# Reciprocal row sums spread by GpSimd and transposed, and the router's prefix sum in four products, in a two-block transformer kernel

## The chip, the cores and the metric

The kernel runs on one core of a Trainium2 chip. The metric is the device time of one execution in microseconds; three executions of the kernel before were timed.

The names of the engines: PE is TensorE (matrix products; PEld is its weight load, which is the loading of the stationary operand), DVE is VectorE, ACT is ScalarE, POOL is GpSimd, SP is SyncE, which here issues the loads of weights.

## The reference

The program is a chain of two transformer blocks with two layers each, on 512 tokens of width 1024, in 32-bit floating point. What matters here:

- Block 1, each layer: a mixer with two attentions over 512 keys (grouped-query with 8 heads of 64, and latent attention with 8 heads), a cross-attention to 256 memory tokens (4 heads of 128), and a mixture of 16 experts in which each expert picks its 64 best tokens.
- Block 2, each layer: among others a neighbourhood attention and a differential attention (4 heads each) over the tokens and 256 context tokens.

Every attention is a softmax swept over blocks of 128 queries:

```
s = jnp.einsum('bqkgd,btkd->bkgqt', qblk, k).astype(jnp.float32) * scale
p = jax.nn.softmax(s, axis=-1).astype(v.dtype)
return jnp.einsum('bkgqt,btkd->bqkgd', p, v)
```

The router:

```
affinity = jax.nn.softmax((h @ w_router).astype(jnp.float32), axis=-1)
gate, idx = lax.top_k(jnp.swapaxes(affinity, 1, 2), cap)
x_in = jax.vmap(lambda hb, ib: hb[ib])(h, idx)
```

## The kernel before

Each engine has its own program, written out in one order; they meet through four step counters (`tensor_step`, `vector_step`, `scalar_step`, `pool_step`). `done(keys)` counts a step and names what it ends, and `eng.wait_ge(*after(key))` waits for it. There is no scheduler: the order of the calls in each engine's function is the order of work. Activations lie transposed, with features on the partitions and tokens along the columns.

An attention goes through its heads in pairs and its 512 queries in four blocks of 128; the two heads of a pair and one block are a unit pair. For each pair TensorE makes the scores (`score`), VectorE takes the row maxima (`tops`), ScalarE the exponentials with their row sums (`exps`, into a column of the ring `RS`), TensorE transposes them (`turn`), ScalarE and VectorE copy that out of PSUM, and TensorE multiplies with the values (`values`), so that the output of a pair of heads is 128 feature rows (64 for each head) by 512 queries. `attend_blocks` holds this order, with turns one block and values two blocks behind the scores.

After the fourth block of a pair of heads the output is scaled. The row sums stand as a column for each block and head: queries on the partitions. The output has queries along the columns. VectorE takes the reciprocal (`shares` of VectorE, line 2460, key `rs`) of the 128x8 numbers in `RS`. TensorE turns them (`shares`, line 977, key `rb`): for each block and head a product whose stationary operand is one column of `RS`, repeated 64 times, and whose moving operand is the identity, which gives the reciprocals along the columns of 64 rows. ScalarE copies this from PSUM to the buffer `RB` (`shares`, line 1746, key `rbc`), and VectorE multiplies the output with it (`out_scaled`, lines 2465 to 2470), which frees `RB`. Each stage has one `RB`. In memory attention a unit is one head, `heads` is 1, and the column is repeated 128 times.

There are 36 such outputs: in each layer of block 1 four of grouped-query (`og`), four of latent (`om`) and four of memory attention (`ox`); in block 2 two of neighbourhood (`on`) and two of differential attention (`od`) in each layer, and in its layer 0 two each for the context (`onc`, `odc`, with two query blocks instead of four).

GpSimd works on the side: rotary products (lines 3190 and 3227), sums of squares for norms (`add_square`, line 3200), low parts of numbers split in two, some DMA loads. It runs in its own order too, and waits at each step.

The router picks tokens by their rank. VectorE finds each expert's 64 best (lines 2677 and 2679), which gives a 0/1 matrix `MK` of 512 tokens by 16 experts, as four blocks of 128 tokens. TensorE counts, for each token, the chosen tokens before it (key `pos`, lines 1228 to 1234): for block c, one product with a strictly triangular matrix `before` and c products with a matrix of ones, 10 products of 128x16. VectorE makes one-hot rows from the counts (line 2698), and TensorE gathers the experts' tokens with them (`gather`). Then the experts' weights stream in, 1 MB at a time through eight buffers.

Almost all products and transpositions are issued by two one-line helpers, `mm` (line 854) and `tr` (line 855): these two lines stand for TensorE in the profile.

Of the kernel before, what the change touches and what calls it, by code (L numbers as in the profile page):

```python
# [31 lines left out]
P = 128  # L32
# [3 lines left out]
TB = T // P  # L36
# [175 lines left out]
class Steps:  # L212
# [9 lines left out]
    def after(self, key):  # L222

        sem, value = self.known[key] if self.known is not None else ("tensor_step", 1)
        return self.sems[sem], value
# [61 lines left out]
def build(nc, A, known):  # L287

    ctx = ExitStack()
    with ctx:  # L290
# [501 lines left out]
        def _(eng):  # L792
# [184 lines left out]
            def shares(okey, S, nq, heads):  # L977

                eng.wait_ge(*after(("rs", okey)))
                o = take_bank(("rb", okey))  # L980
                r = S["RS"].get(okey)
                rows = P // heads
                for q in range(nq):
                    for h in range(heads):
                        i = mm(o[rows * h:rows * h + rows, q * P:(q + 1) * P], r[:, q * heads + h:q * heads + h + 1].broadcast_to([P, rows]), mat("ident"))
                i.then_inc(*done(("out", ("rb", okey)), S["RS"].free(okey)))

# [20 lines left out]
            for l in range(L):  # L1008
# [220 lines left out]
                if PB.former:  # L1229
                    eng.wait_ge(*after(PB.former))  # L1230
                for c in range(TB):
                    for b in range(c + 1):
                        i = mm(o[:, c * EXPERTS:(c + 1) * EXPERTS], mat("before" if b == c else "one"), S["MK"][:, b, :], b == 0, b == c)
                i.then_inc(*done(("out", ("pos", l))))
# [447 lines left out]
        def _(eng):  # L1682
# [63 lines left out]
            def shares(okey, S, nq):  # L1746
                b = S["RB"].take(okey)
                if S["RB"].former:
                    eng.wait_ge(*after(S["RB"].former))
                copy(b[:, 0:nq * P], ("rb", okey), PB.get(("rb", okey))[:, 0:nq * P], ("rbc", okey))  # L1750
# [1428 lines left out]
        def _(eng):  # L3179
# [5 lines left out]
            def cosine(key, rkey, S, tab_c, rows=P, ring="QR"):  # L3185
# [5 lines left out]
                eng.wait_ge(pool_step, done.count)  # L3191

            def add_square(S, tag, n, k):

# [21 lines left out]
            for l in range(L):  # L3216
# [5 lines left out]
                for t in range(5):  # L3222
                    cosine(("qn", l, t), ("g", l, t), S, S["TAB"][:, 0, :], ring="QN")
                for h in range(HQ):
                    q = S["QM"].get((l, h))[64:96, :]
                    eng.wait_ge(*after(("qr", l, h)))
                    eng.tensor_tensor(q, q, S["TAB"][64:96, 2, :], MUL).then_inc(*done(("qc", l, h)))
                    eng.wait_ge(pool_step, done.count)
                    if h == 2:

                        eng.wait_ge(*after(("out", ("S", ("g", l, 3, TB - 1, 1)))))
                        eng.dma_start(B["mem", l]["MR"], A["mem"].rearrange("(k p) t -> p k t", p=P)).then_inc(small[("mem", l)], 16)
                    if h == 4:
                        add_squares(S, [(("og", l), T)])
                add_squares(S, [(("mn", l), CT)])
                add_squares(S, [(("mem", l), T)])
# [22 lines left out]
            for l in range(L):  # L3259
# [16 lines left out]
                for n, u in enumerate(units("n", l, range(2), TB)):  # L3276
# [7 lines left out]
                    if n == 4 * TB * l + 3:  # L3284
# [6 lines left out]
                        for i, at in enumerate(VALUE_AT):  # L3291
                            eng.dma_start(S["V"][:, i, :], by_place[at:at + 16]).then_inc(value_windows, 16)
                        st.put(("vw", l), ("value_windows", 16 * len(VALUE_AT) * (l + 1)))
                for other in meet(("df", l)):
                    eng.wait_ge(*other)
# [3 lines left out]
                for j in range(2):  # L3299
# [6 lines left out]
                    eng.wait_ge(pool_step, done.count)  # L3306
                    eng.tensor_tensor(S["QL"][:, j, 0:n], S["Q"][:, j, 0:n], S["QH"][:, j, 0:n], SUB).then_inc(*done(("dql", l, j)))
                if l == 0:
                    for k in range(1, KD - 1):
# [86 lines left out]
```

## Time and profile before

| | |
|---|---|
| median of three runs | 3004.63 us (3003.12 to 3005.75) |
| span of the profiled execution, first to last instruction | 3003.8 us |
| its own time | not recorded beside the span; the median of the runs is 0.8 us above the span |
| mean granted TensorE clock | 0.977 of full speed |
| busy: TensorE, VectorE, ScalarE, GpSimd | 2816.4, 1422.1, 1129.1, 238.4 us |
| chain that ended last, shares of the span | TensorE 82%, VectorE 7%, DMA 4%, ScalarE 4%, GpSimd 2% |

How to read it: busy times of the engines overlap. A busy share near the whole span doesn't say that each stage is bound by that engine, so stages are looked at one by one. The granted clock is the part of full speed (2.4 GHz) at which TensorE was let run; 0.5 is 1.2 GHz.

### The profile page before, as it was taken

How to read it: one execution, taken by the hardware profiler on the slowest of the kernel's cores; microseconds unless marked ns; L12 is line 12 of the kernel's file. 1: busy time of each engine (PE TensorE's matmuls, PEld its weight loads, DVE VectorE, ACT ScalarE, POOL GpSimd, SP SyncE). 2: the span in 40 equal slices, each digit the busy share in tenths (PEclk: the TensorE clock that was granted, in tenths of full speed). 3: DMA queues.
4: the chain of work that ended last, by engine and by line, in shares of the span. 5: the costliest groups of instructions: out<-in, count | busy, mean ns of one | idle time of the engine just before them, and what ended most of it. 6: DMA issues, size and time to landing. Idle time of an engine off the chain costs nothing.

```text
span 3003.8 us, 40104 instructions
## 1 busy us (share of the span) xinstructions
PE 2816.4 (94%) x16212; PEld 2094.2 (70%) x16212; DVE 1422.1 (47%) x2150; ACT 1129.1 (38%) x1920; POOL 238.4 (8%) x229
## 2 busy tenths in 40 slices
PE   7999979989999979999999789999999999799998
PEld 5657854536658745447877578888888787578886
DVE  6665532237666333244555763333334654753444
ACT  4664431124665321135233652222222542643332
POOL 0011020000011110001011010000001111000001
PEclk9999989999999989999999899999999999999999
DMA  4011249981002259993435122223320234222220
GB/s 157 29 43 59 86 173 415 415 366 64 29 29 100 100 237 418 414 395 127 144 115 153 40 76 113 112 114 128 124 84 16 88 122 130 81 84 99 98 99 28
DMA packets 67909, 428.28 MB, mean 143 GB/s; under 512 B 7968, under 2 KB 8352, under 8 KB 20368
## 3 DMA queue, kind: packets, MB, share of 16 engines
q1 hardware_dynamic: 62144, 407.96, 35.6%
q0 software_dynamic: 4432, 15.67, 1.6%
q8 instruction: 131, 2.15, 0.3%
q10 hardware_dynamic: 1152, 2.10, 0.2%
q14 instruction: 50, 0.41, 0.0%
HBM read 416.78 MB, written 8.91 MB: 142 GB/s over the span
## 4 chain that ended last, share of the span: by engine, by line
PE 82%; DVE 7%; DMA 4%; ACT 4%; issue 2%; POOL 2%; SPq 0%; DVEq 0%; ACTq 0%; POOLq 0%
PE banks L854 78%; PE banks L855 4%; DMA weight<-in_w_up 3%; ACT arena L1685 3%; DVE arena L2390 3%; POOL arena L3200 2%; DVE arena L3046 1%; DVE arena L2679 0%; DVE weight_part L2494 0%; DMA block_tokens_high<-df_stage 0%; DVE arena L2677 0%; DMA weight<-in_ada_w 0%; ACT weight_part L1685 0%; DVE x L2390 0%; POOL block_tokens_low L3214 0%
## 5 line engine op out<-in xcount | busy, mean ns | idle before, releaser
L1685 ACT ACTIVATE arena<-banks 128x512 f32<-128x512 f32 (+2 forms) x513 | 281.2, 550 | 885.0 <-PE banks L854 779.4
L854 PE MATMUL banks<-weight,arena 128*64 128x512 f32 (+4 forms) x2136 | 429.1, 573 | 21.3 <-DMA weight<-in_w_up 9.2
L854 PE MATMUL banks<-hidden,weight_part 128*128 128x512 f32 (+1 forms) x2304 | 446.8, 355 | 0.0
L854 PEld LDWEIGHTS banks<-hidden,weight_part 128*128 128x128 f32 x2304 | 381.2, 189 | 70.4 <-issue 3.8
L854 PE MATMUL banks<-tokens_high,weight_part 128*128 128x512 f32 (+1 forms) x1536 | 409.0, 357 | 10.0 <-ACT tokens_high L1685 10.0
L2494 DVE TENSOR_TENSOR weight_part<-weight,weight_part 128x2048 fp32r<-128x2048 f32 x124 | 285.8, 2308 | 194.8 <-ACT weight_part L1685 194.7
L1685 ACT ACTIVATE weight_part<-weight 128x2048 fp32r<-128x2048 f32 x124 | 236.4, 1908 | 349.7 <-PE banks L854 336.4
L854 PEld LDWEIGHTS banks<-weight,arena 128*64 128x64 f32 (+2 forms) x2136 | 150.9, 135 | 255.4 <-issue 233.8
L854 PEld LDWEIGHTS banks<-tokens_high,weight_part 128*128 128x128 f32 x1536 | 273.9, 190 | 62.5 <-DVE arena L2390 16.0
L3200 POOL TENSOR_TENSOR arena<-arena 128x512 f32<-128x512 f32 (+1 forms) x89 | 116.0, 1303 | 1974.3 <-ACT arena L1685 1707.4
L854 PE MATMUL banks<-tokens_low,weight_part 128*128 128x512 f32 (+1 forms) x768 | 264.7, 354 | 0.0
L2390 DVE SCALAR_TENSOR_TENSOR x<-banks,arena,x 128x512 f32<-128x512 f32 x192 | 142.6, 749 | 188.3 <-PE banks L854 187.5
L854 PE MATMUL banks<-arena 128*64 128x128 f32 (+3 forms) x2048 | 220.6, 311 | 7.9 <-DVE arena L2453 2.8
L1685 ACT ACTIVATE arena<-banks,arena 128x512 f32<-128x512 f32 (+2 forms) x264 | 182.2, 695 | 84.3 <-DVE arena L3046 51.3
L855 PE MATMUL banks<-mats,arena 128*128 128x128 f32 (+1 forms) x1112 | 169.0, 286 | 42.9 <-DVE arena L2682 21.1
L3150 DVE TENSOR_TENSOR hidden<-arena,hidden 128x768 fp32r<-128x768 f32 (+1 forms) x64 | 52.8, 826 | 306.6 <-ACT hidden L1685 306.6
L855 PEld LDWEIGHTS banks<-mats,arena 128*128 128x128 f32 (+1 forms) x1112 | 129.7, 145 | 97.5 <-issue 47.1
L854 PEld LDWEIGHTS banks<-arena 128*64 128x64 f32 (+2 forms) x2048 | 145.5, 150 | 56.0 <-issue 34.6
L854 PE MATMUL banks<-block_tokens_high,weight_part 128*128 128x512 f32 (+1 forms) x640 | 166.7, 357 | 4.4 <-ACT block_tokens_high L1685 2.6
L2390 DVE SCALAR_TENSOR_TENSOR arena<-arena 128x512 f32<-128x512 f32 (+5 forms) x228 | 121.4, 544 | 87.5 <-ACT arena L1685 81.0
L1685 ACT ACTIVATE arena<-arena 128x512 f32<-128x512 f32 (+6 forms) x254 | 145.9, 591 | 43.4 <-DVE arena L3008 19.8
L2441 DVE TENSOR_REDUCE arena<-banks 128x1 f32<-128x512 f32 (+1 forms) x160 | 97.7, 633 | 131.8 <-PE banks L854 129.4
(216 smaller groups left out, 3879.6 us busy)
## 6 DMA issues: line engine op xcount, KB each, us to landing
weight<-in_w_gate SPq DMA_DIRECT2D x64, 1024.0 KB, 13.6
weight<-in_w_up SPq DMA_DIRECT2D x64, 1024.0 KB, 8.1
weight<-in_w_down SPq DMA_DIRECT2D x64, 1024.0 KB, 11.2
weight<-in_w_ff SPq DMA_DIRECT2D x64, 1024.0 KB, 4.8
weight<-in_ada_w SPq DMA_DIRECT2D x48, 1024.0 KB, 6.3
weight<-in_w_in SPq DMA_DIRECT2D x28, 1024.0 KB, 5.2
weight<-in_w_o SPq DMA_DIRECT2D x8, 1024.0 KB, 4.8
weight<-in_w_mem_kv SPq DMA_DIRECT2D x8, 1024.0 KB, 4.9
```

The source lines that it names most:

```text
L854: mm = lambda o, a, b, first=True, last=True: eng.matmul(o, a, b, start=first, stop=last, skip_group_check=True)
L855: tr = lambda o, a, rows=P: eng.transpose(o, a, mat("ident", rows, rows))
L1685: act = lambda o, i, f=ACT.Copy, **k: eng.activation(o, i, f, **k)
L2390: stt = lambda o, a, s, b, p, q: eng.scalar_tensor_tensor(out=o, in0=a, scalar=s, in1=b, op0=p, op1=q)
L2441: eng.tensor_reduce(s[:, 0:1], PB.get(("S", u))[:, 0:n], AX, MAX, negate=True).then_inc(*done(("nb", u)))
L2494: tt(low, raw_of(key), high, SUB).then_inc(*done(("split", key)))
L3046: eng.tensor_reduce(s[:, half:half + 1], PB.get_pair(key)[:, 0:T + CT if u[0] == "d" else CT], AX, MAX, negate=True).then_inc(*done(("nb", ...
L3150: tt(hid[:, 4 + m, 0:N], t[:, 0:N], hid[:, m, 0:N], SUB).then_inc(*done(("hid", l, s, m), S["RT"].free((l, s, m))))
L3200: eng.tensor_tensor(a, a, squares_of(tag, S).get((tag, k))[:, 0:n], ADD).then_inc(*done(squares_of(tag, S).free((tag, k)), *((("summed", t ...
```

## The change

In the places with two heads, GpSimd first writes the reciprocals out: `spread` waits for VectorE's reciprocal and copies each of the 128x8 numbers 64 times into `RB` (128x512). TensorE then transposes `RB`, one 128x128 transposition for each query block, instead of two products with the identity. ScalarE copies the result over `RB` as before, but no longer takes the buffer: GpSimd does. In memory attention (`heads == 1`) nothing is spread: the column repeated 128 times is transposed directly, four times as before, instead of multiplied. The `spread` calls are placed by hand in GpSimd's program. In the router the prefix sum becomes four products: the triangular matrix with all four blocks side by side (64 columns), and then, for each of the first three blocks, the matrix of ones with that block, repeated for all later blocks (48, 32 and 16 columns).

```
 def shares(okey, S, nq, heads):                       # TensorE
-    eng.wait_ge(*after(("rs", okey)))
+    eng.wait_ge(*after(("rs" if heads == 1 else "spread", okey)))
     o = take_bank(("rb", okey))
-    r = S["RS"].get(okey)
-    rows = P // heads
     for q in range(nq):
-        for h in range(heads):
-            i = mm(o[rows * h:rows * h + rows, q * P:(q + 1) * P], r[:, q * heads + h:q * heads + h + 1].broadcast_to([P, rows]), mat("ident"))
-    i.then_inc(*done(("out", ("rb", okey)), S["RS"].free(okey)))
+        i = tr(o[:, q * P:(q + 1) * P], S["RS"].get(okey)[:, q:q + 1].broadcast_to([P, P]) if heads == 1 else S["RB"].get(okey)[:, q * P:(q + 1) * P])
+    i.then_inc(*done(("out", ("rb", okey)), *((S["RS"].free(okey),) if heads == 1 else ())))
...
-    for c in range(TB):                               # TensorE, key pos
-        for b in range(c + 1):
-            i = mm(o[:, c * EXPERTS:(c + 1) * EXPERTS], mat("before" if b == c else "one"), S["MK"][:, b, :], b == 0, b == c)
+    mm(o[:, 0:TB * EXPERTS], mat("before"), S["MK"].rearrange("p c e -> p (c e)"), True, False)
+    for b in range(TB - 1):
+        later = TB - 1 - b
+        i = mm(o[:, (b + 1) * EXPERTS:TB * EXPERTS].rearrange("p (c e) -> p c e", c=later), mat("one"),
+               S["MK"][:, b:b + 1, :].broadcast_to([P, later, EXPERTS]), False, b == TB - 2)
...
 def shares(okey, S, nq):                              # ScalarE
-    b = S["RB"].take(okey)
-    if S["RB"].former:
-        eng.wait_ge(*after(S["RB"].former))
+    if okey[0] == "ox":
+        S["RB"].take(okey)
+        if S["RB"].former:
+            eng.wait_ge(*after(S["RB"].former))
+    b = S["RB"].get(okey)
     copy(b[:, 0:nq * P], ("rb", okey), PB.get(("rb", okey))[:, 0:nq * P], ("rbc", okey))
...
+def spread(okey, S, nq):                              # GpSimd
+    b = S["RB"].take(okey)
+    if S["RB"].former:
+        eng.wait_ge(*after(S["RB"].former))
+    eng.wait_ge(*after(("rs", okey)))
+    eng.tensor_copy(b[:, 0:nq * P].rearrange("p (a b) -> p a b", a=2 * nq),
+                    S["RS"].get(okey)[:, 0:2 * nq].unsqueeze(2).broadcast_to([P, 2 * nq, P // 2])).then_inc(*done(("spread", okey), S["RS"].free(okey)))
...
     for t in range(5):                                # GpSimd, first attentions
         cosine(("qn", l, t), ("g", l, t), S, S["TAB"][:, 0, :], ring="QN")
+    for j in range(2):
+        spread(("og", l, j), S, TB)
     for h in range(HQ):
...
+        if h in (0, 2):
+            spread(("og", l, 2 + h // 2), S, TB)
+        if h in (4, 6):
+            spread(("om", l, h // 2 - 2), S, TB)
         if h == 4:
             add_squares(S, [(("og", l), T)])
+    for j in range(2, 4):
+        spread(("om", l, j), S, TB)
...
+        if n == 4 * TB * l + 13:                      # GpSimd, bias loads of neighbourhood attention
+            spread(("on", l, 0), S, TB)
+    spread(("on", l, 1), S, TB)
+    for j in range(2 if l == 0 else 0):
+        spread(("onc", l, j), S, 2)
...
+    for j in range(2):                                # GpSimd, differential attention
+        spread(("od", l, j), S, TB)
+        if l == 0:
+            spread(("odc", l, j), S, 2)
```

On TensorE, one of the 28 places with two heads, here that of the first grouped-query output of layer 0; `arena` holds `RS` and `RB`, `mats` the identity, and the two rows on top are the values of the fourth block:

```order
 L854 MATMUL banks<-arena 64x128 [waits vector_step,scalar_step]
 L854 MATMUL banks<-arena 64x128 x7
-L854 MATMUL banks<-mats,arena 64x128 [waits vector_step]
-L854 MATMUL banks<-mats,arena 64x128 x7
+L855 MATMUL banks<-mats,arena 128x128 [waits vector_step,pool_step]
+L855 MATMUL banks<-mats,arena 128x128 x3
 L854 MATMUL banks<-weight,arena 128x512 [waits scalar_step]
 L854 MATMUL banks<-gqa_high 128x512 [waits scalar_step,vector_step]
```

Eight products have become four transpositions, and the wait has gained GpSimd's counter. On TensorE in the router, with the transposition of the mask ahead and the gather behind:

```order
 L855 MATMUL banks<-mats,arena 128x16 [waits vector_step,scalar_step]
 L855 MATMUL banks<-mats,arena 128x16 x3
-L854 MATMUL banks<-arena,mats 128x16 [waits vector_step]
-L854 MATMUL banks<-arena,mats 128x16 x9
+L854 MATMUL banks<-arena,mats 128x64 [waits vector_step]
+L854 MATMUL banks<-arena,mats 128x48
+L854 MATMUL banks<-arena,mats 128x32
+L854 MATMUL banks<-arena,mats 128x16
 L854 MATMUL banks<-one_hot,rows_high 128x256 [waits pool_step,vector_step,scalar_step]
 L854 MATMUL banks<-one_hot,rows_high 128x256 x3
```

Ten products have become four, of 160 columns in all in both forms. GpSimd's program for the first attentions of layer 0 before (line 3227 is the rotary product of a latent head, 3200 a sum of squares, here of the grouped-query outputs):

```order
11 L3190 TENSOR_TENSOR arena<-arena 128x512 [waits vector_step,pool_step] x4
12 L3227 TENSOR_TENSOR arena<-arena 32x512 [waits scalar_step,pool_step] x3
13 L3232 DMA arena<-in_mem 128x8x256 [waits tensor_step,pool_step]
14 L3227 TENSOR_TENSOR arena<-arena 32x512 [waits scalar_step]
15 L3227 TENSOR_TENSOR arena<-arena 32x512 [waits scalar_step,pool_step]
16 L3200 TENSOR_TENSOR arena<-arena 128x512 [waits scalar_step,pool_step] x3
17 L3227 TENSOR_TENSOR arena<-arena 32x512 [waits scalar_step,pool_step] x3
```

and in the changed kernel, where line 3200 is the copy of `spread`, 3239 the rotary product and 3210 the sum of squares:

```order
12 L3200 COPY arena<-arena 128x512 [waits vector_step,pool_step]
13 L3200 COPY arena<-arena 128x512 [waits vector_step]
14 L3239 TENSOR_TENSOR arena<-arena 32x512 [waits scalar_step]
15 L3200 COPY arena<-arena 128x512 [waits vector_step,pool_step]
16 L3239 TENSOR_TENSOR arena<-arena 32x512 [waits scalar_step]
17 L3239 TENSOR_TENSOR arena<-arena 32x512 [waits scalar_step,pool_step]
18 L3244 DMA arena<-in_mem 128x8x256 [waits tensor_step,pool_step]
19 L3200 COPY arena<-arena 128x512 [waits vector_step]
20 L3239 TENSOR_TENSOR arena<-arena 32x512 [waits scalar_step]
21 L3239 TENSOR_TENSOR arena<-arena 32x512 [waits scalar_step,pool_step]
22 L3200 COPY arena<-arena 128x512 [waits vector_step,pool_step]
23 L3210 TENSOR_TENSOR arena<-arena 128x512 [waits scalar_step]
```

Eight copies now stand between GpSimd's other steps there; the fifth is ahead of the sums of squares.

## Rows read from the trace of the kernel before

**Rows 1.** The page: span and instructions, busy time of each engine.

```profile
span 3003.8 us, 40104 instructions
PE 2816.4 (94%) x16212; PEld 2094.2 (70%) x16212; DVE 1422.1 (47%) x2150; ACT 1129.1 (38%) x1920; POOL 238.4 (8%) x229
```

**Rows 2.** Windows: stretch, its us, busy of PE, PEld, DVE, ACT, POOL, clock, DMA, GB/s.

```profile
98.00:235.00 137.00, 136.26 (x1036) 84.45 (x1033) 90.62 (x136) 88.71 (x197) 16.04 (x12) 1.00 0.08 31
...
1642.00:1732.00 90.00, 68.00 (x462) 50.35 (x463) 70.49 (x136) 60.45 (x131) 0.00 (x0) 0.81 0.28 78
```

**Rows 3.** Timeline, first grouped-query output, layer 0: start us, us, engine, line, what.

```profile
106.18 0.20 DVE L2460 RECIPROCAL arena<-arena 128x8 f32<-128x8 f32 x1
...
110.57 1.04 PE L854 MATMUL banks<-mats,arena 128*64 128x128 f32 x16
...
111.54 0.30 PEld L854 LDWEIGHTS banks<-weight,arena 128*128 128x128 f32 x2 [0.17 <-ACT arena L1685]
```

**Rows 4.** Timeline, four transpositions and the next work, neighbourhood attention, layer 0.

```profile
1538.44 0.66 PE L855 MATMUL banks<-mats,arena 128*128 128x128 f32 x4
...
1539.03 0.85 PEld L854 LDWEIGHTS banks<-arena 128*64 128x64 f32 x16 [0.17 <-issue]
```

**Rows 5.** Timeline of PE, a memory attention output, layer 0.

```profile
347.06 1.06 PE L854 MATMUL banks<-mats,arena 128*128 128x128 f32 x8
347.96 0.60 PE L854 MATMUL banks<-arena 128*128 128x256 f32 x2
```

**Rows 6.** Timeline, first context output of neighbourhood attention.

```profile
1559.67 0.18 DVE L2460 RECIPROCAL arena<-arena 128x4 f32<-128x4 f32 x1
...
1560.77 0.64 PE L854 MATMUL banks<-mats,arena 128*64 128x128 f32 x8
...
1561.34 0.66 PE L855 MATMUL banks<-mats,arena 128*128 128x128 f32 x4
```

**Rows 7.** Timeline, last latent-attention output, layer 0.

```profile
235.32 0.20 DVE L2460 RECIPROCAL arena<-arena 128x8 f32<-128x8 f32 x1 [0.93 <-ACT arena L1685]
...
237.74 1.07 PE L854 MATMUL banks<-mats,arena 128*64 128x128 f32 x16
```

**Rows 8.** Line 2460, all reciprocals: ns min/median/max, first and last start us, forms.

```profile
L2460 DVE RECIPROCAL arena<-arena x36: 165/194/203, 106.2 to 2606.1; 128x8 f32<-128x8 f32 x24, 128x4 f32<-128x4 f32 x12
```

**Rows 9.** Groups by form, POOL: busy us, mean ns of one, idle before.

```profile
L3200 POOL TENSOR_TENSOR arena<-arena 128x512 f32<-128x512 f32 x65 | 89.6, 1378 | 1874.7 <-ACT arena L1685 1609.3 <-PE banks L854 262.6
...
L3305 POOL CAST df_QH<-arena 128x512 fp32r<-128x512 f32 x2 | 1.2, 612 | 0.1
```

**Rows 10.** Timeline, around the fifth output of layer 0 and the sums of squares.

```profile
178.55 4.64 POOL L3200 TENSOR_TENSOR arena<-arena 128x512 f32<-128x512 f32 x3 [1.60 <-ACT arena L1685]
...
178.60 0.20 DVE L2460 RECIPROCAL arena<-arena 128x8 f32<-128x8 f32 x1
...
179.48 0.90 DVE L2564 TENSOR_TENSOR arena<-arena 32x512 f32<-32x512 f32 x1
180.41 1.64 DVE L2568 TENSOR_TENSOR arena<-arena 32x512 f32<-32x512 f32 x1
...
187.21 1.12 PE L854 MATMUL banks<-arena,mats 128*128 128x512 f32 x2
```

**Rows 11.** Timeline, router of layer 0: prefix sum and first products of the gather.

```profile
409.11 4.45 PE L854 MATMUL banks<-arena,mats 128*128 128x16 f32 x20 [0.39 <-DVE arena L2686]
...
415.93 1.19 PE L854 MATMUL banks<-one_hot,rows_high 128*128 128x256 f32 x4 [2.37 <-DVE one_hot L2698]
```

**Rows 12.** Windows around the router and the gather of both layers.

```profile
394.00:426.00 32.00, 17.73 (x108) 16.62 (x108) 18.45 (x40) 10.61 (x20) 9.84 (x8) 0.68 0.03 13
400.00:420.40 20.40, 9.49 (x45) 9.34 (x46) 13.51 (x30) 3.29 (x6) 4.53 (x4) 0.50 0.00 1
...
1074.80:1079.20 4.40, 4.34 (x20) 4.37 (x21) 3.56 (x6) 0.55 (x1) 0.00 (x0) 0.50 0.00 0
1079.30:1084.00 4.70, 4.70 (x41) 4.70 (x41) 0.00 (x0) 1.19 (x2) 0.00 (x0) 1.00 0.00 0
```

## Prediction

> **What bounds the kernel now.** I read the page first: one execution spans 3003.8 us and TensorE is busy for 94% of it [rows 1]. A busy TensorE can still wait behind others in one stage, so I then asked for windows over the stages that the change touches. From 98 to 235 us (layer 0's two first attentions, 32 blocks of two heads) TensorE is busy for 136.26 of 137 us at full granted clock, VectorE for 90.6 and ScalarE for 88.7: here the order of the products sets the time, and what TensorE no longer does comes off the end. From 1642 to 1732 us (differential attention, layer 0) it is busy for 68.0 of 90 at 0.81: there others set part of the pace [rows 2]. The timeline then shows single places where sums of softmax rows are turned.
>
> **What is removed, per place.** The kernel turns reciprocal row sums once for each output of an attention: 36 places. I measure a place from the start of its first product to the start of the next work on TensorE.
> - With two heads and four query blocks, 16 records (eight products of 64 columns, two records each) start at 110.57 and the next work at 111.54: 0.97 us, of which 0.17 is the wait of that next work [rows 3]. The new form is four transpositions of 128x128, one record each. The trace has that group in another place, with the same kind of wait behind it: 1538.44 to 1539.03, 0.59 us [rows 4]. So 0.38 us less. There are 16 such places in the first attentions of both layers, four in neighbourhood and four in differential attention.
> - With one head (memory attention, eight places), eight records of 128x128 take 347.06 to 347.96, 0.90 us [rows 5]; four transpositions of the stationary broadcast take 0.59 as above. 0.31 less.
> - With two query blocks (four places for the context), 1560.77 to 1561.34 is 0.57 us [rows 6]; two transpositions should save half of 0.38, 0.19.
>
> **What is added.** GpSimd writes each reciprocal 64 times into the buffer that ScalarE later overwrites, 128x512 numbers from 128x8, and TensorE waits for that. No such copy with a repeated source is in the trace. The nearest rows are GpSimd's own one-input cast of 128x512, 0.61 us, and its two-input sum of that size, 1.38 us in the mean and 1.55 where three of them ran beside VectorE [rows 9, 10]. I take 0.7, since one input is the nearer form, and keep 0.6 and 1.55 as bounds. The cover is the gap from the end of the reciprocal to the first product: 106.38 to 110.57, 4.2 us, in the first place [rows 3]; 235.52 to 237.74, 2.2 us, in the last of that stage [rows 7]. I went through all 36 reciprocals in this way [rows 8]; among the 24 places with four query blocks and two heads that 2.2 is the shortest gap. At 1.55 us plus 0.2, an allowance for two semaphores (0.17 is what such a step shows in [rows 4]), every one of them is covered. The one short gap is the first context place: 1559.85 to 1560.77, 0.92 us [rows 6], for a copy of half the size (0.4 to 0.8 by halving the bounds); at worst 0.1 us of waiting. So I cost the copy at nothing, and if that cover were gone it would cost its lateness 24 times.
>
> GpSimd works in order, so I also looked at what stands behind each new wait. In the first attentions the copy for the fifth output is put ahead of three sums of squares. Its reciprocal ends at 178.8; the sums ran from 178.55 to 183.2, so they end some 1 us later, and TensorE takes their result only at 187.21 [rows 10]. In neighbourhood attention two bias loads stand behind a copy; they belong to blocks that VectorE has not reached then, so they would wait in any case. The buffer's former user is the multiplication of the output before; that one is done long before. ScalarE no longer waits for it, and nothing is queued anew on VectorE or on SP's queue.
>
> **The router.** Prefix sums over 512 tokens are ten products of 128x16, 20 records, 409.11 to 413.56: 0.22 us each, and VectorE waits for the last [rows 11]. Layer 1 has the same ten. The four new products stream 64, 48, 32 and 16 columns, 160 in all as before, with eight records. So only what a record costs without its columns is saved, 12 times. Upper end: all of 0.22, 2.7 us a layer. Lower end: a record of 128 columns in [rows 5] takes 0.11 us at full clock, so 16 columns at half clock are 0.03, leaving 0.19 and 2.3 us. I take 2.6, 5.2 for both layers. It is on the path: VectorE, the one-hot rows and the gather (415.93) follow in turn [rows 11], and DMA traffic between 394 and 426 is 13 GB/s [rows 12], so the stream of expert weights waits for this stage and does not pace it.
>
> Part of that may be given back by the clock. It is 0.50 from 400 to 420.4 us, so the gather's first 4.5 us run at 1.2 GHz, where 20 records take 4.40 us; at 1.00 41 take 4.70 (layer 1's gather) [rows 12]. If the rise stays where it is while the gather starts 2.6 us sooner, those 2.6 us do the work of 1.4, and 1.2 us a layer is lost. In most phases the rise moves along; I take off 0.6 for both.
>
> **Sum.** 16 places x 0.38 = 6.1. Neighbourhood attention: 4 x 0.38 + 2 x 0.19 = 1.9. Differential attention, the same 1.9, counted half for the waits of [rows 2]: 1.0. Memory attention 8 x 0.31 = 2.5. Router 4.6. Together 16.1 us. The span of 3003.8 is that of the profiled execution; its whole time is not given, and the median of the runs, 3004.6, lies 0.8 above the span. I subtract from the median: 2988.5. Own range of this case: 12 us (router 2.3, nothing from differential attention, half from memory) to 20, so 2984.5 to 2993.
>
> **Rivals.**
> - The spread comes late (slower). TensorE would stop in front of the transpositions with the next block's score queued behind. Over the 24 places and the four half ones I subtract each gap from a copy of length c plus 0.2: 3 us of waiting at c = 3, 15 at c = 4, 25 at 4.5, 36 at 5. It decides at about 4.1 us, and at 5 the kernel would take 2988.5 + 36 = 3024. Against it: GpSimd's work of that size takes 0.6 to 1.55 [rows 9, 10]. For it: the repeated source has no row. 6 in 100.
> - The copies hold up VectorE (no change). VectorE's 32x512 sum took 1.64 us beside a GpSimd sum, where the one before it took 0.90 [rows 10]. If each of 28 copies kept VectorE for its 0.6 us and that reached TensorE each time, 17 us would be lost and the time would be about 3005. Against: VectorE has 46 us to spare of 137 in [rows 2]. 8 in 100. The Trainium skill, "SBUF — State Buffer", section "Who interferes with whom", states the rule: a VectorE instruction with two inputs in SBUF contends with a GpSimd instruction that reads SBUF, and the later one waits. By that rule, the trace agrees: 0.90 and 1.64 in the two rows.
> - The places lie under other work, and only the router counts (less gain): 4.6 and some 2 from the ends of the stages, about 2998. Against it stand the 136.26 of 137 us. 11 in 100.
>
> **Numbers.** Forecast case 0.71; over 20 us of gain 0.04; router only 0.11; held up 0.08; late 0.06. A measurement of this kernel can tell 0.2%, 6 us, from no change. Faster by more: 0.71 + 0.04 + 0.11 and a little of the held-up case, 0.87; within: 0.07; slower: 0.06. The range for eight in ten leaves out the slow cases and reaches up to the router-only one: 2983 to 2997.5.
>
> **What will show it.** In the changed profile: records of the 128x64 form gone, 136 more transpositions of 128x128, the step from first transposition to next work near 0.59 us with no idle time put down to GpSimd before it; GpSimd's copies of 128x512 near 0.7 us; eight records of the prefix sum in 1.8 us. A wait of TensorE for GpSimd, copies over 2 us, VectorE's sums longer beside them, or a gather that stays longer at 1.2 GHz would each make the prediction wrong.

## The result, and the profile after

The changed kernel takes 2986.38 us, the median of four runs, against 3005.19 us before; the ratio is 0.9936, with a 95% interval of 0.9922 to 0.9951. A second set of five runs, timed later beside other kernels, gave 2987.02 us against 3004.9 and 0.9941 (0.9929 to 0.9953). So the gain is 18.8 us in the first set and 17.9 in the second, and the first interval allows 14.7 to 23.4. The forecast was 2988.5 us, in a range of 2983.0 to 2997.5.

The first two lines of the page of the changed kernel answer to [rows 1].

```profile
span 2984.4 us, 39392 instructions
PE 2794.3 (94%) x15844; PEld 2073.2 (69%) x15844; DVE 1422.2 (48%) x2150; ACT 1127.9 (38%) x1920; POOL 259.1 (9%) x257
```

TensorE has 368 records less. That is the count of the plan: 12 in each of 24 places, 6 in each of 4, 4 in each of 8, and 24 in the two routers. It is busy for 22.1 us less and idle for 2.7 us more (span less busy: 190.1 against 187.4). GpSimd has 28 instructions more, VectorE and ScalarE none.

The timeline of the first grouped-query output, to be read beside [rows 3] (start, us, engine, line, what). Line numbers have moved: VectorE's 2460 is 2461 here, GpSimd's sum of squares 3200 is 3210, ScalarE's 1685 is 1684.

```profile
106.30 0.20 DVE L2461 RECIPROCAL arena<-arena 128x8 f32<-128x8 f32 x1
...
106.64 0.61 POOL L3200 COPY arena<-arena 128x512 f32<-128x512 f32 x1 [28.99 <-DVE arena L2461]
...
110.77 0.42 PEld L855 LDWEIGHTS banks<-mats,arena 128*128 128x128 f32 x4 [0.17 <-issue]
110.77 0.66 PE L855 MATMUL banks<-mats,arena 128*128 128x128 f32 x4
111.16 0.30 PEld L854 LDWEIGHTS banks<-weight,arena 128*128 128x128 f32 x2
...
111.27 1.02 PE L854 MATMUL banks<-weight,arena 128*128 128x512 f32 x2
...
112.22 0.50 PE L854 MATMUL banks<-gqa_high 64*128 64x512 f32 x2
```

The last of these lines before the change:

```profile
112.60 0.50 PE L854 MATMUL banks<-gqa_high 64*128 64x512 f32 x2
```

The copy starts 0.14 us behind the reciprocal, takes 0.61 us and ends 3.5 us ahead of the first transposition. The next matrix starts to load 0.39 us after that, with no wait in brackets, and its product starts after 0.50 us. Before, the step was 0.97 us with a wait of 0.17 in it. That wait has not gone: 0.17 us of the loader's idle time now stand in front of the first transposition, which starts 0.20 us behind the product ahead of it, for 0.10 before. From the first record of the turning to the products with `gqa_high` it is 2.03 us before and 1.45 now, and with the 0.10 lost in front the place saves 0.48.

A memory attention output answers to [rows 5]: 0.43 us from the first transposition to the next product, for 0.90.

```profile
343.60 0.60 PE L855 MATMUL banks<-mats,arena 128*128 128x128 f32 x4
...
344.03 0.60 PE L854 MATMUL banks<-arena 128*128 128x256 f32 x2
```

The router of layer 0 answers to [rows 11]: eight records in 1.89 us for twenty in 4.45.

```profile
404.36 1.89 PE L854 MATMUL banks<-arena,mats 128*128 128x64 f32 x8 [0.39 <-DVE arena L2687]
...
408.58 1.19 PE L854 MATMUL banks<-one_hot,rows_high 128*128 128x256 f32 x4 [2.34 <-DVE one_hot L2699]
```

All copies stand in one row (ns: least, median, most), and below it who was held up by them. That list is empty, and none of TensorE's waits in the whole profile names this line. VectorE is busy for 1422.2 us, 1422.1 before.

```profile
L3200 POOL COPY arena<-arena x28: 403/616/2502, 106.6 to 2585.3; 128x512 f32<-128x512 f32 x24, 128x256 f32<-128x256 f32 x4
its engine sat idle before it (us, times) until:
  DVE arena L2461: 338.1, 26
who waited for it (us, times):
```

The copies of over 2 us are explained at the end.

**Where the time came from.** VectorE runs the same 2150 instructions before, after and in these experiments, so one instruction can be found in every profile. The table gives how much longer or shorter a stretch between two such marks is than in the profile of before, in us. The marks are named by their start there. A: the changed kernel; A2: its second profile; the others are the experiments of the next section.

| stretch (start and end before) | A | A2 | router only | turns only | memory by products | turned twice | later by products |
|---|---|---|---|---|---|---|---|
| first attentions, layer 0 (100.79 to 251.31) | -3.59 | -3.59 | -0.04 | -3.57 | -3.59 | -0.10 | -3.60 |
| first attentions, layer 1 (765.14 to 914.68) | -3.57 | -3.58 | -0.01 | -3.58 | -3.58 | -0.11 | -3.61 |
| memory, layer 0 (345.27 to 394.94) | -1.29 | -1.42 | 0.00 | -1.30 | +0.03 | -0.10 | -1.72 |
| memory, layer 1 (1000.17 to 1056.11) | -1.71 | -1.74 | +0.44 | -1.72 | +0.42 | -0.09 | -1.32 |
| prefix sum, layer 0 (394.94 to 413.67) | -2.56 | -2.56 | -2.56 | 0.00 | -2.55 | -2.56 | -2.56 |
| prefix sum, layer 1 (1056.11 to 1072.63) | -2.56 | -2.56 | -2.56 | 0.00 | -2.56 | -2.56 | -2.55 |
| gather and first experts, layer 0 (413.67 to 468.04) | +0.78 | +0.60 | +0.73 | +0.95 | -0.57 | +0.49 | +0.99 |
| gather, layer 1 (1072.63 to 1093.42) | +0.48 | +0.62 | -0.42 | -0.53 | -0.40 | -0.32 | -0.17 |
| neighbourhood, layer 0 (1527.14 to 1565.84) | -1.05 | -1.05 | 0.00 | -1.05 | -1.05 | +0.10 | +0.02 |
| neighbourhood, layer 1 (2458.49 to 2482.95) | -0.39 | -0.40 | +0.14 | -0.92 | -0.40 | +0.32 | +0.23 |
| differential, layer 0 (1565.84 to 1738.63) | -2.45 | -3.71 | +0.05 | -4.55 | -6.16 | -3.32 | -2.92 |
| differential, layer 1 (2482.95 to 2653.93) | +2.54 | +0.17 | +5.30 | +0.26 | -1.10 | -0.12 | +0.22 |

The first attentions, the prefix sums and layer 0's neighbourhood attention repeat to some hundredths of a microsecond. The differential stretches do not: two profiles of the changed kernel differ there by 1.3 and 2.4 us, and the old form (router only, later by products) gives +0.05 and -2.92 in layer 0. The memory stretch of layer 1 moves by 0.4 us by itself: it is +0.44 in router only, whose memory attention is the old one.

The stretches do not cover the whole time. In A they sum to -15.4 of the 19.4 us between the two spans, in A2 to -19.2 of 18.0. The rest lies where the code is the same: from 1093.42 to 1527.14 A is 2.98 us shorter than before, A2 2.27 longer and turns only 5.09 longer.

### The profile page after: what moved, and what is told of

Read it like the earlier page. It is cut to its first block, busy times and chain, and to the rows that moved or that the text cites. A ratio compares the mean times of both kernels' runs of the same rounds, so it can differ in the third digit from the quotient of the medians.

```text
span 2984.4 us, 39392 instructions
## 1 busy us (share of the span) xinstructions
PE 2794.3 (94%) x15844; PEld 2073.2 (69%) x15844; DVE 1422.2 (48%) x2150; ACT 1127.9 (38%) x1920; POOL 259.1 (9%) x257
## 4 chain that ended last, share of the span: by engine, by line
PE 82%; DVE 7%; ACT 3%; DMA 3%; issue 2%; POOL 2%; SPq 0%; DVEq 0%; ACTq 0%; POOLq 0%
PE banks L854 78%; PE banks L855 4%; DVE arena L2391 3%; ACT arena L1684 3%; DMA weight<-in_w_up 2%; POOL arena L3210 2%; DVE arena L3047 1%; DVE weight_part L2495 1%; DVE arena L2680 0%; DVE x L2391 0%; DVE arena L2678 0%; DMA block_tokens_high<-df_stage 0%; DMA weight<-in_ada_w 0%; ACT weight_part L1684 0%; POOL block_tokens_low L3224 0%
## 5 line engine op out<-in xcount | busy, mean ns | idle before, releaser
L855 PE MATMUL banks<-mats,arena 128*128 128x128 f32 (+2 forms) x1248 | 189.2, 286 | 43.2 <-DVE arena L2683 20.4
L855 PEld LDWEIGHTS banks<-mats,arena 128*128 128x128 f32 (+2 forms) x1248 | 144.2, 145 | 101.6 <-issue 52.3
L854 PEld LDWEIGHTS banks<-tokens_low,weight_part 128*128 128x128 f32 x768 | 144.2, 189 | 20.3
```

Source lines behind the costliest of these rows:

```text
L854: mm = lambda o, a, b, first=True, last=True: eng.matmul(o, a, b, start=first, stop=last, skip_group_check=True)
L855: tr = lambda o, a, rows=P: eng.transpose(o, a, mat("ident", rows, rows))
```

## The experiments

**The parts apart.** "Router only" is the kernel before with the four products; "turns only" is the changed kernel with the ten products put back.

```diff
-for c in range(TB):
-    for b in range(c + 1):
-        i = mm(o[:, c * EXPERTS:(c + 1) * EXPERTS], mat("before" if b == c else "one"), S["MK"][:, b, :], b == 0, b == c)
+mm(o[:, 0:TB * EXPERTS], mat("before"), S["MK"].rearrange("p c e -> p (c e)"), True, False)
...
```

> The kernel before with the router's prefix sum in four products, and nothing else of the change. Theory (the stage waits for this sum, and the stream of expert weights waits for the stage): the eight records take about 1.9 us where twenty took 4.45, VectorE's next instruction starts 2.56 us sooner in each layer, all of it stays to the end, so 5.1 us less than the kernel before, ratio 0.9983. Rival 1 (the clock gives half a microsecond to a microsecond a layer back in the gather): 3.5 to 4.5 us less. Rival 2 (the expert stage is paced by its weights, so an earlier start of the gather is lost there): 0 to 1 us less.

> The changed kernel with the router's old ten products put back: the spread and the transpositions alone. Theory (each place gives what its own two records show): 16 x 0.48 + 8 x 0.46 + 8 x 0.5 + 4 x 0.3 us are 16.6 us by the places; of the differential attention's places part stands beside waits, so 14 to 16 us less than the kernel before, ratio 0.9948 to 0.9953. Rival (part of the measured 18 us comes from the expert stages, whose weights happened to arrive earlier in the one profile): 10 to 12 us less.

Router only takes 2999.9 us (11 runs) beside 3006.03 before. The ratio is 0.9982 (0.9974 to 0.9991), which is about 5.4 us. Turns only takes 2990.3 us, 0.9949 (0.9937 to 0.9961), about 15 us. Each gains clear of its interval, and together they make the whole within their intervals. The time alone does not part the router's theory (5.1) from its rival 1 (3.5 to 4.5); the stretches are closer. In the table the prefix sums give 2.56 us a layer in every kernel that has the four products and 0.00 in the one that has not. The gather's stretch of layer 0 is 0.78 us longer in the changed kernel, but 0.95 in turns only, where the router gains nothing: that loss is not the price of an earlier gather.

The clock can be looked at directly. From the gather's start TensorE runs at 1.2 GHz for 4.6 and 4.4 us (layers 0 and 1) before the change, and in turns only for 5.1 and 3.2. In the six profiles of the table with the four products it is 3.1 to 6.2 us, 4.4 in the mean. Had the rise stayed where it was, it would be some 7 (4.4 and 2.56, an estimate). So it moves along, and no loss of 0.6 us shows above the scatter.

**Memory attention by products again**, all else as changed:

```diff
 for q in range(nq):
-    i = tr(o[:, q * P:(q + 1) * P], S["RS"].get(okey)[:, q:q + 1].broadcast_to([P, P]) if heads == 1 else S["RB"].get(okey)[:, q * P:(q + 1) * P])
+    if heads == 1:
+        i = mm(o[:, q * P:(q + 1) * P], r[:, q:q + 1].broadcast_to([P, P]), mat("ident"))
+    else:
+        i = tr(o[:, q * P:(q + 1) * P], S["RB"].get(okey)[:, q * P:(q + 1) * P])
```

> The changed kernel with the eight memory attention outputs turned by products again, as before. Theory (0.46 us a place, all on the path): 3.7 us slower than the changed kernel, which is 2986.4, so 2990.1, ratio to before 0.9950. By the prediction's size of 0.31 a place, 2.5 us slower, 2988.9. Rival (the places lie under VectorE's and ScalarE's work, since TensorE waits in this stage): 0 to 1 us slower.

It takes 2987.32 us, 0.9940 (0.9927 to 0.9953), where the theory said 2990.1: by its time it can't be told from the changed kernel. The table tells them apart: the two memory stretches take 0.03 and 0.42 us more than before in place of 1.29 and 1.71 less, 3.4 us for the eight places (0.4 of it can be the scatter of layer 1), and no other stretch that repeats has moved. The rival, that these places lie under other work, falls.

**Neighbourhood and differential attention by products again** (twelve places, no copies for them):

```diff
-eng.wait_ge(*after(("rs" if heads == 1 else "spread", okey)))
+spread = okey[0] in ("og", "om")
+eng.wait_ge(*after(("spread" if spread else "rs", okey)))
...
+    for h in range(heads):
+        i = mm(o[rows * h:rows * h + rows, q * P:(q + 1) * P], r[:, q * heads + h:q * heads + h + 1].broadcast_to([P, rows]), mat("ident"))
```

> The changed kernel with the twelve outputs of neighbourhood and differential attention turned by products again, as before; the spread stays in the first attentions. The prediction counts these twelve at 1.9 + 1.0 = 2.9 us. By what their own records show (about 0.5 a place of four blocks, 0.3 to 0.4 of two) they are 8 x 0.5 + 4 x 0.35 = 5.4 us if all of it is on the path. So 2.9 or 5.4 us slower than the changed kernel at the same mean clock: 2988 to 2992.

It takes 2988.36 us, 0.9940 (0.9927 to 0.9952), 1.8 us slower than the changed kernel's 2986.56 (the median of its nine runs) and inside the interval. The table gives the neighbourhood's part: 1.05 us in layer 0 and 0.4 to 0.9 in layer 1. The differential part cannot be read from it. So 2.9 and 5.4 stay undecided.

**Every share turned twice**, `for q in [*range(nq)] * 2`, 136 records more:

> The changed kernel with every transposition of a share done twice into the same place: 136 records of 128x128 more, and nothing else. It tells what 0.44 us more on TensorE costs at each of the 36 places. Theory (TensorE sets the time at nearly all of them): 32 x 0.44 + 4 x 0.22 = 15 us by the records, 13 to 15 us slower than the changed kernel, about 3000. Rival (at many places others set the pace and the products lie under their work): 4 to 8 us slower; the windows then show the shift missing in those stages.

It takes 2998.92 us (12 runs), 0.9976 (0.9968 to 0.9985). That is 12.4 us slower than the changed kernel, a little under the theory's 13 to 15 and far from the rival's 4 to 8. A stretch of the first attentions, eight places, loses 3.49 and 3.46 us, 0.44 a place, which is all that the second four records can cost. There TensorE's path is the time.

**The changed kernel once more:**

> The changed kernel as it is, timed beside the others of this set, to have more of its runs and a second profile. Theory (the scatter of single runs follows the mean clock, some 1.25 us for 0.001): the median is 2984 to 2988, the first attentions last as in the first profile to within 0.1 us, and the differential attention's stages differ from it by a microsecond or two either way with their share of half clock. Rival (the first four runs were lucky): 2990 or more.

It takes 2987.02 us, as the theory had it. Single runs scatter by 3 us to either side, and with the mean clock: of 46 runs of the kernel before, the 19 at a mean granted clock of 0.976 average 3006.8 us and the eight at 0.978 average 3002.5. Over 99 runs of the kernels within 20 us of each other the slope is 1.26 us for 0.001 (correlation -0.66). Brought to one clock, 0.977, by that slope, the changed kernel is at 2985.7, router only at 3001.0 and before at 3005.2, turns only at 2991.5, memory by products at 2989.1 (3.4 slower), later by products at 2990.1 (4.5 slower), turned twice at 3000.8 (15.2 slower). Those differences are close to what the places show. Yet the last three kernels have the higher mean clocks (0.978 to 0.979 against 0.976), and whether that is chance or belongs to them is not settled, so these are no more than a second reading.

**The copy made longer.** Each copy four and seven times over, TensorE waiting for the last:

```diff
+for z in range(7):
     eng.tensor_copy(b[:, 0:nq * P].rearrange("p (a b) -> p a b", a=2 * nq),
...
+    eng.wait_ge(pool_step, done.count)
```

> The changed kernel with each of GpSimd's 28 copies made four times into the same place, one after the other, TensorE waiting for the last. At 0.62 us a copy and a little between them, the four take 2.6 to 2.8 us. Theory (the copy is covered by the gap from the reciprocal to the first transposition, which is 2.2 us or more at the places of four blocks, 3 us or more at nearly all): TensorE waits some 2 us in all, 2988 to 2990. Rival 1 (the copies hold up VectorE by 0.6 us each and that reaches TensorE): 84 more copies cost 50 us. Rival 2 (the waits behind the copy on GpSimd decide): 5 to 10 us, with TensorE's waits put down to GpSimd's other lines.

> The same with seven copies, 4.5 to 5 us in all. Theory (in-order TensorE stops in front of the transpositions for what the gap does not cover; prediction: it decides at 4.1 us, 36 us of waiting at 5): 24 to 36 us slower than the changed kernel, 3010 to 3022, of it two thirds in the first attentions of both layers, 8 to 11 in the neighbourhood attention and at most 1 in the differential one; the waits of TensorE name GpSimd's copy. Rival (the lateness is made good later, since other stages wait anyway): under 15 us.

With four it takes 2997.34 us, 0.9970 (0.9959 to 0.9981), 10.8 us slower than the changed kernel where the theory said 2. With seven it takes 3046.19 us, 1.0134 (1.0120 to 1.0147), 59.6 us slower where it said 24 to 36. The mechanism is the theory's; its sizes are not. TensorE's waits on the copy (us in total, times, longest), of the kernel with four and then of the one with seven:

```profile
PE banks L855 <- POOL arena L3201: 6.2, 5, 2.2
```

```profile
PE banks L855 <- POOL arena L3201: 39.7, 24, 4.3
```

With seven, the copies end 4.8 us behind the reciprocal where nothing disturbs them (0.16, then seven times 0.61 with 0.06 between two). In the first attentions TensorE stands idle for the end of the last copy less the gap, to within 0.2 us: 0.52 us at the first place with its gap of 4.19, 2.47 at the eighth with 2.22. Two things were missing. Where VectorE runs an instruction with two inputs from SBUF (the on-chip memory that holds `arena`), a copy takes longer: 0.95 to 1.03 us for 0.61 at four places of each layer's first attentions, and 2.6 us once in each layer's neighbourhood attention. With four copies 4.5 us of the 6.2 stand at these last two places. And the rest of the kernel slows down. The page of the kernel with seven copies:

```profile
span 3043.9 us, 39572 instructions
PE 2817.5 (93%) x15844; PEld 2086.1 (69%) x15844; DVE 1426.8 (47%) x2150; ACT 1128.6 (37%) x1920; POOL 367.3 (12%) x425
```

TensorE's idle time grew by 36.3 us (226.4 against 190.1), and the same 15844 records took 23.2 us longer: together the 59.5 us of the span. With it goes a lower granted clock, 0.969 in the mean against 0.978. Windows show it (us, busy of PE, PEld, DVE, ACT, POOL, clock, DMA share, GB/s), first 205 to 235 us in the changed kernel, then the same time with seven copies, whose work is some 9 us behind by then, and a part of it:

```profile
205.00:235.00 30.00, 29.99 (x224) 19.13 (x224) 18.73 (x30) 16.35 (x40) 2.49 (x3) 1.00 0.18 71
```

```profile
205.00:235.00 30.00, 27.41 (x182) 16.22 (x181) 20.76 (x31) 16.48 (x39) 11.42 (x16) 0.94 0.19 72
214.00:220.00 6.00, 6.00 (x13) 2.07 (x14) 1.66 (x3) 2.08 (x4) 1.26 (x1) 0.72 0.02 3
```

TensorE had stood still for 2.39 us in front of the transpositions at 213.97, and part of what follows runs at 1.2 GHz; without the stops the changed kernel stays at 2.4 through all of layer 0's first attentions.

```profile
213.97 0.66 PE L855 MATMUL banks<-mats,arena 128*128 128x128 f32 x4 [2.39 <-POOL arena L3201]
```

The rival that the copies hold up VectorE by their whole length falls: 168 more of them add 4.6 us to its busy time in all. So does the rival of the waits behind the copy: with four copies TensorE waits 10.5 us for GpSimd's sums, and 10.3 in the changed kernel.

**VectorE in GpSimd's place.** First the reciprocal itself writes the 512 columns, then a copy of VectorE's behind the small reciprocal:

```diff
-eng.reciprocal(r, r).then_inc(*done(("rs", okey)))
+eng.reciprocal(b[:, 0:n * P // 2].rearrange("p (a b) -> p a b", a=n), r.unsqueeze(2).broadcast_to([P, n, P // 2])).then_inc(*done(("spread", okey), S["RS"].free(okey)))
```

> The changed kernel without GpSimd's copies: VectorE's reciprocal reads each row sum 64 times and writes the 128x512 buffer itself. Theory (what gains is that TensorE does four transpositions; who spreads does not matter while it is covered): the wider reciprocal takes some 0.65 us for 0.20, within 3 us of the changed kernel. Rival (VectorE has the next block's work behind it and passes the delay on, above all in the differential attention): 28 x 0.45 = 12.6 us slower.

> The changed kernel with the 28 copies made by VectorE, right behind its reciprocal of 128x8, in place of GpSimd: the wide reciprocal of the run before cost 3.35 us of VectorE, a copy of 128x512 should cost it 0.4 to 0.7. Theory (who spreads does not matter while TensorE's gap covers it): within 4 us of the changed kernel. Rival (VectorE's place in front of the next block's work is worth its whole 0.6 us): 28 x 0.6 = 17 us slower, as the kernel before.

With the wide reciprocal it takes 3036.99 us, 1.0105 (1.0091 to 1.0119), 50 us slower than the changed kernel, which neither theory nor rival had. The row that differs:

```profile
L2466 DVE RECIPROCAL arena<-arena x28: 1747/3346/3354, 105.6 to 2636.4; 128x512 f32<-128x512 f32 x24, 128x256 f32<-128x256 f32 x4
```

It takes 3.35 us and not 0.65, so this run says nothing of who should spread. The second run does, where VectorE makes the copy; its group by form (busy us, mean ns of one, idle before):

```profile
L2468 DVE COPY arena<-arena 128x512 f32<-128x512 f32 x24 | 11.8, 492 | 2.1
```

It takes 2990.1 us, 0.9951 (0.9939 to 0.9963): 3.5 us slower than the changed kernel and well short of the rival's 17. Layer 0's first attentions last 146.94 us, as with GpSimd's copy (146.93). So who spreads hardly matters there, as the theory had it.

**An attempt to go further**, with no turning at all for 14 places:

```diff
+eng.dma_start(at.rearrange("c t -> t c"), S["RS"].get(okey)[:, 0:2 * nq], allow_slow_non_contiguous=True).then_inc(shares_out, 16)
+eng.wait_ge(shares_out, 16 * len(sent))
+for h in range(2):
+    eng.dma_start(b[64 * h:64 * h + 64, :].rearrange("p (q t) -> p q t", q=nq), at.rearrange("(q h) t -> h q t", h=2)[h:h + 1, :, :].broadcast_to([64, nq, P])).then_inc(shares_in, 16)
```

> An attempt to go further: for 14 of the 16 outputs of the first attentions TensorE turns nothing. GpSimd sends the 128x8 reciprocals to memory as eight rows and reads them back to 64 partitions each, so the transpositions and ScalarE's copy fall away. Theory: 14 x 0.49 = 6.9 us less than the changed kernel, about 2979, if the two transfers (some 3 us each by the landing times of GpSimd's transfers, 6.5 us with their issue) are done when VectorE multiplies, 6.5 us after the reciprocal. Rival: they are late, VectorE stops with the next block's sums behind it, and TensorE waits 1 to 3 us at each place: 10 to 35 us slower than the changed kernel.

It takes 3101.9 us, 1.0324 (1.0311 to 1.0338), 115 us slower than the changed kernel where the rival said 10 to 35. The rival's mechanism holds; its size does not. GpSimd's timeline at the first place (the bracket is its wait for the first transfer), VectorE's multiplication, and TensorE's waits for VectorE's copies, which stand behind such multiplications:

```profile
107.03 0.97 POOL L3212 DMA_DIRECT2D shares_stage<-arena  x1 [29.43 <-DVE arena L2463]
116.61 1.26 POOL L3218 DMA_DIRECT2D arena<-shares_stage  x2 [8.62 <-DMA shares_stage<-arena]
```

```profile
121.39 0.69 DVE L2480 TENSOR_TENSOR arena<-banks,arena 128x512 f32<-128x512 f32 x1 [7.27 <-DMA arena<-shares_stage]
```

```profile
PE banks L859 <- DVE arena L2463: 74.4, 17, 9.8
```

Sending 1024 numbers of 4 bytes lands 8.6 us after its issue has ended, for the 3 us that I had taken; reading them back lands in 3.5. From the reciprocal's end to the multiplication it is 15 us for 6.5.

## Why the prediction was right, step by step

The direction, the mechanism and the bound were right: what TensorE no longer does comes off the end, the copy is covered, and the router is on the path. The sum was 16.1 us and the measured gain 18.8 (17.9 in the second set). The intervals of both sets hold 16.1, so the whole time cannot judge the sum; the stretches can. That the sum comes so close is in part luck: its terms miss in both directions. They are:

- **First attentions, 6.1: measured 7.2.** The step that was mis-sized is 0.38 a place. It took the new form at 0.59 us from [rows 4], where the next work waited 0.17 us behind the fourth record. In the changed kernel nothing waits there at twelve places, and the step is 0.49 us. It is 0.58 at the second place of each layer, which has that wait, and at the last of each layer the next work comes 1.86 us behind the start, for 2.33 before. Counted from the product ahead to the second product behind, with the 0.10 us that each place now loses in front, the places save 0.48 twelve times, 0.29 twice and 0.35 twice: 7.1, close to the 7.2 of the stretches. Turning twice shows that this is on the path.
- **Neighbourhood, 1.9: measured 1.05 in layer 0 and 0.4 to 0.9 in layer 1.** Each place's own records shrink as much as elsewhere (0.48 to 0.59 us with four blocks, 0.29 and 0.37 with two), but not all of that shortens the stage. Part is the wait that moved: the first transposition starts 0.20 us behind the product ahead of it, for 0.07 to 0.10 before. Counted as above, the places save 1.35 us in layer 0 and 0.92 in layer 1, which turns only reaches. What takes the rest was not tested.
- **Differential, 1.0 by counting half: not settled.** Profiles of one kernel differ there by more than the term.
- **Memory, 2.5: 3.0 in one profile, 3.4 by undoing it.** The same 0.59 was too much here: the step is 0.44 us at most, and each place saves 0.46.
- **Router, 2 x 2.6 less 0.6 for the clock: 2 x 2.56.** The eight records took 1.89 us for the 1.8 forecast. That the clock takes back 0.6 was not seen: the rise moved along with the gather, and the gather's stretches lie between -0.57 and +0.99 us in layer 0 and between -0.53 and +0.62 in layer 1, and turns only, with the old prefix sum, stands near the two ends (+0.95, -0.53).
- **The copy, 0.7 us at no cost: 0.61 to 0.62 us, at no cost.** No wait of TensorE names it. The prediction had called copies over 2 us a sign of being wrong. Two came, 2.31 and 2.50 us, at places of differential attention whose gaps are 4.24 and 4.18 us, so TensorE waits for neither.

Of the rivals, "late" has the right mechanism, but it sets in sooner. The prediction had it decide at a copy of 4.1 us, counting the waits of undisturbed copies alone. With four copies (2.8 us undisturbed) the kernel is 8.1 us faster than before and with seven (4.8 us) 40.7 slower. On a line between them, an estimate, it turns at about 3.1 us; the true point lies somewhat higher, since more places run out of their gap as the copy grows. It is sooner because a microsecond of waiting cost 1.5 in the run with seven. "The copies hold up VectorE" falls by its size. The prediction's reading for it was off: it set 0.90 us beside 1.64, as if only the second had been held up, but both sums ran beside GpSimd's, and the same two lines take 0.69 and 0.68 at the other places. "Only the router counts" falls by turns only.

## What to carry to other kernels

Where one engine is busy for all of a stage, count its records there, and measure old and new form from the work ahead to the work behind. A wait in the reference row is not part of the form; here it moved to the other side of the place, and was saved or paid again by what stood there. Work moved to an idle engine is free up to the gap that it must fit in, but measure that gap against the worst copy, with what else shares its path, and not against the median. Past the gap, waiting can cost more than its own length: here 1.5 times, with the granted clock falling from 0.978 to 0.969. Changes of a tenth of a per cent are better read from stretches between the same two instructions in several profiles than from the whole time.

## What the runs showed of the hardware

- **A copy of GpSimd's waits for VectorE where VectorE began first.** Two rows of the changed kernel:

```profile
1705.21 2.26 DVE L2495 TENSOR_TENSOR weight_part<-weight,weight_part 128x2048 fp32r<-128x2048 f32 x1
...
1705.42 2.31 POOL L3200 COPY arena<-arena 128x256 f32<-128x256 f32 x1 [8.51 <-DVE arena L2461]
```

  The subtraction takes 2.26 us, as at the same place before the change; the copy, 0.40 us elsewhere, starts 0.21 us later and ends 0.26 us after it. The copy at 2585.33 took 2.50 us in the same way. The Trainium skill, "SBUF — State Buffer", section "Who interferes with whom", says that the order of issue decides who is blocked; the trace agrees, with 2.26 and 2.31. With four copies VectorE is held up too, where copies were under way when it began: a sum takes 0.98 us, 0.68 in the changed kernel, and the two copies beside it 0.96 and 0.95 for 0.61.

```profile
136.74 3.32 POOL L3201 COPY arena<-arena 128x512 f32<-128x512 f32 x4 [1.52 <-DVE arena L2461]
...
137.92 0.98 DVE L2569 TENSOR_TENSOR arena<-arena 32x512 f32<-32x512 f32 x1
```

- **GpSimd's one-input copy is faster than its sums**: 0.61 us against 1.38 for 128x512 in [rows 9]. The Trainium skill, "GPSIMD Engine Reference", section "Elementwise — side-by-side cycle accounting", gives 769 ns for 512 elements as its best case; 613 ns was measured here, and the measurement decides.
- **A reciprocal on VectorE costs by its columns**: 0.20 us for 8, 1.75 for 256, 3.35 for 512, where a copy of 512 takes 0.49. The Trainium skill, "VectorE: DVE Perf Modes", section "First, the fixed hardware budget", says that the reciprocal repeats its divide step 8 times; 3.35 to 0.49, a factor of 6.8, agrees with that in kind; no run here shows the repeats themselves.
- **These single numbers landed late**: 4 KB sent as 1024 single numbers took 8.5 to 10.8 us behind their issue at the 14 places.
